# An S5 mixer without arithmetic on GpSimd, its setup rebuilt and its projection issued beside the setup

### Which function is being tuned?

```python
def s5_mixer(u, lam_re, lam_im, log_step, b_re, b_im, c_re, c_im, d, w_glu, b_glu, x0_re, x0_im):
    # 32 groups of 16 channels, each with 64 complex states
    lr = minimum(lam_re, -1e-4); li = lam_im; dt = exp(log_step)
    a = exp(lr * dt) * (cos(li * dt) + 1j * sin(li * dt))
    z = (a - 1) / (lr + 1j * li)
    bb = z * (b_re + 1j * b_im)
    x_t = a * x_{t-1} + bb @ u_t                 # an associative scan over t
    y = Re(c @ x_t) + d * u_t
    y = gelu(y)
    return y * sigmoid(y @ w_glu + b_glu), x_last

# in the layer:
h = rms_norm(x); q, f, i, g, u = split(h @ w_in_ab)
x = x + concat(hgrn2(q, f, i, g), s5(u)) @ w_out_ab
```

### What does the change do?

The input tables lose their zeros (two groups of 16 channels in one partition row no longer stand in a block of 32 that is half zero): 512 columns become 256. The small steps on 16 values run ahead of HGRN2, the parameter loads are issued in HGRN2's last tile, and so is the load of the projection's weights. B·a^d and C·a^d stand side by side in one tile `Z` of 2 x 512 and take each power in four VectorE instructions; ScalarE spreads them into the padded bf16 tables. The projection is issued around the diagonals, its 20 results taken out of PSUM by ScalarE and VectorE in turn, between the powers. GpSimd's part of the table E, of the rotation back and of gelu moves to VectorE, and the order of the gated output changes. The weights of the gated output are loaded after the last block sums, not after the last output.

```diff
+def sp_s5_early():                       # called in HGRN2's last tile
+    sp.wait_ge(H.kt_ok.at(g_last - 1, 1))
+    sp.wait_ge(ss_ok.at("h", g_last - 1))
+    sp.wait_ge(H.r_ps.at(g_last, 1))
+    for r in range(2):
+        sp(Y.dma_start(out=d_Bp[r][:], in_=I["s5_bp"][r]))...
+        Y.dma_start(out=d_bT[r][:], in_=I["s5_bT"][r])...
+        Y.dma_start(out=d_Z[0][:, r, 256:512], in_=I["s5_cT"][r])...
 def dve_s5_setup():
-    for v in range(4):
-        for c in range(4):
-            dve(V.tensor_tensor(d_dg[q % 4][:], ident[...].broadcast_to([P, 4, 128]), d_v[...], ALU.mult))
+    for v in range(4):
+        dve(V.tensor_tensor(d_dg[v % 2][:], d_I2[...].broadcast_to([P, 16, 64]), bc(a, 64), ALU.mult))
...
     for d in range(1, SB + 1):
-        dve(V.tensor_tensor(t0, C0[0][:], bc(are, 32), ALU.mult))          # 512 wide, all of these
-        tt(t1, C0[1][:], bc(aim, 32), ALU.mult)
-        dve(V.tensor_tensor(C1[0][:], t0, t1, ALU.add))
-        if d < SB:
-            dve(V.tensor_tensor(f0, W(d - 1, 0), d_az[:, 0, :], ALU.mult))
-            tt(f1, W(d - 1, 1), d_az[:, 1, :], ALU.mult)
-            dve(V.tensor_tensor(W(d, 0), f0, f1, ALU.subtract))
-            dve.wait_ge(Wp_ok.at(d))
-            dve(V.tensor_tensor(W(d, 1), d_p[0][:], d_p[1][:], ALU.add))
+        dve(V.tensor_tensor(Z1[:], Z0[:], d_Mre[...].broadcast_to([P, 2, 512]), ALU.mult))
+        dve(V.tensor_tensor(d_t1[:, 0, :], Z0[:, 1, :], d_Mim[:], ALU.mult))
+        dve(V.scalar_tensor_tensor(d_t1[:, 1, :], Z0[:, 0, :], -1.0, d_Mim[:], ALU.mult, ALU.mult))
+        dve(V.tensor_tensor(Z1[:], Z1[:], d_t1[:], ALU.add))
+        if 2 * d + 3 < len(u_groups):
+            dve_s5_u(2 * d + 3)
 def act_s5_setup():
...
     for d in range(SB + 1):
-        A.copy(s_W[r][:, d], d_Wf[d % 2][r][:])                            # two of 512
-        A.copy(s_CA[r][:, d - 1], d_Cf[d % 2][r][:])                       # two of 512
+        A.activation(s_W[r][:, d, :, 64 * h:64 * h + 64], Z[:, r, 0:256]..., AF.Copy, scale=s_half[:, h:h + 1])   # four of 256
+        A.copy(s_CA[r][hs, d - 1, :, 16 * h:16 * h + 16], wide(Z[hs, r, 256:512]))                              # four of 64 x 256
+        if 2 * d + 4 < len(u_groups):
+            act_s5_u(2 * d + 4)
 def pe_s5_setup():
     for v in range(4):
-        for c in range(4):
-            for m in range(4):
-                T.matmul(ps[32 * m:32 * m + 32, 128 * c:128 * c + 128], d_ones[:, :], d_dg[...][:, m, :])
+        pe_s5_u(v)
+        pe_s5_dg(v)
+    for k in range(4, len(u_groups)):
+        pe_s5_u(k)
     pe.wait_ge(bb_ok.at(1))
     pe.wait_ge(C16_ok.at(SB - 1))
...
 def dve_s5_E():                          # per doubling
-    dve(V.tensor_tensor(t, s_E[0][:, :, 0:m], br, ALU.mult))               # tp on GpSimd
+    dve(V.tensor_tensor(t, s_E[0][:, :, 0:m], br, ALU.mult))
+    dve(V.tensor_tensor(tp, s_E[1][:, :, 0:m], bi, ALU.mult))
...
-def pool_s5_back(i):
+def dve_s5_back(i):                      # the same six operations of 2 x 256
...
 def dve_s5():
     dve_s5_rot(0)
+    dve_s5_back(0)
     dve_s5_rot(1)
+    dve_s5_back(1)
...
     for ti in range(NU):
-        dve_s5_g(ti + 1)
-        dve_s5_post(ti)
+        dve_s5_cubic(ti + 1)
+        dve_s5_gated(ti, (0, 1))
+        dve_s5_gelu(ti + 1)
+        dve_s5_gated(ti, (2, 3))
         if ti >= 1:
             dve_s5_x(ti - 1)
 def pool_s5_load():
-    pool.wait_ge(y_ps.at(3, 3))
+    pool.wait_ge(V_ps.at(7))
 def act_program():
     act_hgrn_setup()
+    act_s5_small()
     act_hgrn()
 def dve_program():
     dve_hgrn_setup()
+    dve_s5_small()
     dve_hgrn()
```

More of the change, by code:

```diff
@@ L1645, in emit @@
     mix_buffers(H, ar, 1, F32, 2, 2)
+    h_spot = ar.spot
+    d_z = ar("s5_z", [P, 2, 16], F32)
+    d_ar = ar("s5_ar", [P, 2, 16], F32)
+    s_e8 = ar("s5_e8", [P, 2, 16], F32)
+    s_rho = ar("s5_rho", [P, 16], F32)
     H.wcol = lambda k, c0, m: H.w[:, k, c0:c0 + m]
@@ L1919, in pool_hgrn @@
                 pool_F(H, t - 1)
+            if not nx:
+                pool_s5_w()
             pool_unit(H, h_unit(t, 0))
@@ L2233, in emit @@
     s_ssm = ar("ssm", [P, 8], F32)
[L2234 to L2237, removed]
+    s_half = ar("half", [P, 2], F32)
+    if ar.at > h_spot["s5_z"]:
+        raise ValueError("the decays run into the block weights")
+    s_xst = nc.alloc_sbuf_tensor_at("s_xst", [P, 2, 16], F32, offset=h_spot["s5_z"])
+    s_a4 = d_ar
     ar = Arena(u_end)
@@ L2259, in emit @@
[L2259 to L2267, removed]
@@ L2268, in emit @@
-    d_cp = [ar(f"d_cp{r}", [P, 512], F32) for r in range(2)]
+    d_sq = ar("d_sq", [P, 32], F32)
+    if ar.at > h_spot["h_on16"] + 2048:
+        raise ValueError("the decays' scratch is longer than the buffer that it borrows")
+    ar = Arena(u_end)
+    d_Z1 = ar("d_Z1", [P, 2, 512], F32)
+    d_I2 = ar("d_I2", [P, 64], F32)
+    d_sel = ar("d_sel", [P, 32], F32)
+    if ar.at > h_spot["h_fg"]:
+        raise ValueError("the setup's scratch runs into the input weights")
+    ar = Arena(h_spot["h_bt"])
@@ L2269, in emit @@
+    d_Z = [ar("d_Z0", [P, 2, 512], F32), d_Z1]
+    d_bbc = ar("d_bbc", [P, 4, 16, 32], BF16)
+    d_bb16 = [d_bbc[:, r] for r in range(2)]
+    d_c016 = [d_bbc[:, 2 + r] for r in range(2)]
+    if ar.at > h_spot["h_sq16"] + 4096 or h_spot["h_sq16"] != h_spot["h_bt"] + 4096:
+        raise ValueError("the setup's first powers are not over dead buffers")
+    d_t1 = ar("d_t1", [P, 2, 512], F32)
+    d_Mre = ar("d_Mre", [P, 512], F32)
+    d_Mim = ar("d_Mim", [P, 512], F32)
     if ar.at > u_end + 8192 + 16384 + 8192:
@@ L2270, in emit @@
         raise ValueError("the setup's scratch runs into the weights")
+    ar = Arena(a0_at + 3 * 4 * TT)
+    d_Bp = [ar(f"d_Bp{r}", [P, 256], F32) for r in range(2)]
+    d_bT = [ar(f"d_bT{r}", [P, 256], F32) for r in range(2)]
+    if ar.at > a0_at + KD * 2 * 2048:
+        raise ValueError("the setup's inputs are not over the input weights of the even mixer")
+    d_dg = [ar("d_dg0", [P, 16, 64], F32), nc.alloc_sbuf_tensor_at("s_d_dg1", [P, 16, 64], F32, offset=h_spot["h_bt"] + 8192)]
+    if ar.at > u_end:
+        raise ValueError("the setup's scratch runs past the inputs")
@@ L2320, in emit, with pool_s5_w @@
     s5_wd = I["w_out_ab"].rearrange("k p n -> p k n")[:, 4:8, :]
+    def sp_s5_early():
[3 more added lines that the diff above has]
+        for r in range(2):
+            sp(Y.dma_start(out=d_Bp[r][:], in_=I["s5_bp"][r])).then_inc(*ld_s5.dma("Bp", r))
+            Y.dma_start(out=d_bT[r][:], in_=I["s5_bT"][r]).then_inc(*ld_s5.dma("bT", r))
+            Y.dma_start(out=d_Z[0][:, r, 256:512], in_=I["s5_cT"][r]).then_inc(*ld_s5.dma("cT", r))
+    def pool_s5_w():
+        pool.wait_ge(H.kt_ok.at(g_last - 1, 1))
+        pool.wait_ge(H.qt_ok.at(g_last - 1, 1))
+        pool(G.dma_start(out=s_w[:], in_=I["w_in_ab"].rearrange("k p n -> p k n")[:, :, 2048:2560])).then_inc(*ld_s5w.dma("w"))
     def sp_s5():
-        Y.dma_start(out=d_sm[:], in_=I["s5_sm"]).then_inc(*ld_s5.dma("sm"))
+        Y.dma_start(out=s_half[:], in_=I["s5_half"]).then_inc(*ld_s5.dma("half"))
         Y.dma_start(out=s_ssm[:], in_=I["s5_small"]).then_inc(*ld_s5.dma("ssm"))
[L2326 to L2329, removed]
+        sp.wait_ge(dg_ps.at(3))
+        sp.wait_ge(dset.at("a4"))
         sp.wait_ge(u_ps.at(len(tl512) - 1, 3))
@@ L2340, in bc, with act_s5_small @@
         return v.unsqueeze(2).broadcast_to([P, 16, n])
[L2342 to L2363, removed]
-            if d < SB:
[L2365 to L2372, removed]
+    def act_s5_small():
+        act.wait_ge(ld_s5.at("sm"))
         act(A.activation(d_dt[:], d_sm[:, 2, :], AF.Exp)).then_inc(*aset.done("dt"))
@@ L2400, in act_s5_setup @@
-        act.wait_ge(pset.at("mem"))
-        act.wait_ge(K_ps.at())
-        for m in range(4):
[L2403 to L2425, removed]
-        dve.wait_ge(ld_s5.at("cT", 1))
+    n_set = [0]
@@ new lines, in step, with tt, square, dve_s5_small @@
+    def step(ins):
+        n_set[0] += 1
+        dve(ins).then_inc(*dset.done(n_set[0]))
+        dve.wait_ge(dset.at(n_set[0]))
+    def tt(out, a, b, op):
+        step(V.tensor_tensor(out, a, b, op))
+    def square(re, im, sq):
+        dve(V.tensor_tensor(sq[:, 0:16], re, re, ALU.mult))
+        tt(sq[:, 16:32], im, im, ALU.mult)
+        step(V.scalar_tensor_tensor(im, re, 2.0, im, ALU.mult, ALU.mult))
+        tt(re, sq[:, 0:16], sq[:, 16:32], ALU.subtract)
+    def dve_s5_small():
+        dve.wait_ge(ld_s5.at("sm"))
@@ L2447, in dve_s5_setup @@
         step(V.reciprocal(d_den[:], d_den[:]))
-        zre, zim, are, aim = [d_v[:, v, :] for v in range(4)]
+        zre, zim, are, aim = d_z[:, 0, :], d_z[:, 1, :], d_ar[:, 0, :], d_ar[:, 1, :]
         dve.wait_ge(aset.at("mag"))
@@ L2473, in dve_s5_setup @@
-        for r, op in ((0, ALU.subtract), (1, ALU.add)):
-            dve(V.tensor_tensor(t0, d_bT[r][:], bc(zre, 32), ALU.mult))
-            tt(t1, d_bT[1 - r][:], bc(zim, 32), ALU.mult)
```

(216 more changed lines are left out.)

188 lines of the change are left out of this document (61 added, 127 removed).

### What does the profiler show before the change?

The page is one execution under the profiler, slowest core; times in us unless marked ns, Lnnn a source line. Parts: engine busy times, 40 slices in busy tenths (PEclk is TensorE's granted clock), DMA queues, the critical chain, the costliest instruction groups (busy, mean ns, idle before and its releaser), DMA issues.

```text
span 2773.0 us, 39439 instructions; the slowest of 8 cores (2752.8 to 2773.0 us)
## 1 busy us (share of the span) xinstructions
PE 2158.7 (78%) x14868; PEld 1159.1 (42%) x14868; DVE 1834.0 (66%) x3292; ACT 1359.6 (49%) x2547; POOL 682.1 (25%) x1307
## 2 busy tenths in 40 slices
PE   4788406237579889999997889885779989999994
PEld 2665303123334334444443656564334434444441
DVE  3666594775233488988897565553233598898896
ACT  3676323123332385555554565653243465555555
POOL 1344263551011022122221222321111022212210
PEclk9888757668799999999998999997889999999997
DMA  9111200021699332033125221116695222202103
GB/s 197 41 52 41 43 0 5 1 39 19 101 155 121 52 57 34 14 46 46 24 31 82 68 61 54 54 31 99 104 146 77 51 46 46 38 9 46 24 1 136
DMA packets 157231, 159.01 MB, mean 57 GB/s; under 512 B 9184, under 2 KB 127600, under 8 KB 157040
## 3 DMA queue, kind: packets, MB, share of 16 engines
q0 software_dynamic: 97296, 101.25, 26.0%
q1 hardware_dynamic: 59744, 55.24, 6.8%
HBM read 229.68 MB, written 28.02 MB: 93 GB/s over the span
## 4 chain that ended last, share of the span: by engine, by line
PE 50%; DVE 27%; ACT 10%; issue 6%; DMA 3%; POOL 3%; SPq 0%; DVEq 0%; POOLq 0%; ACTq 0%
PE bank L463 11%; PE bank L1219 8%; PE bank L480 6%; DVE s_cc L558 5%; PE bank L983 4%; PE bank L830 4%; PE bank L1619 3%; DVE s_x L578 3%; DVE s_cc L560 3%; PE bank L1264 3%; PE bank L325 2%; ACT s_x_sq L307 2%; DVE s_x_h L333 1%; DVE s_c_S L1359 1%; PE bank L2555 1%
## 5 line engine op out<-in xcount | busy, mean ns | idle before, releaser
L463 PE MATMUL bank<-s_f_h,s_wup 128*128 128x512 bf16 (+1 forms) x3520 | 662.8, 348 | 44.8 <-DVE s_x L578 42.7
L463 PEld LDWEIGHTS bank<-s_f_h,s_wup 128*128 128x128 bf16 x3520 | 302.8, 99 | 398.3 <-DVE s_x L578 51.3
L527 ACT COPY s_ext<-bank 128x512 f32<-128x512 f32 (+1 forms) x440 | 222.5, 506 | 301.7 <-PE bank L463 301.4
L480 PE MATMUL bank<-s_yb,s_wdn 128*128 128x512 bf16 (+1 forms) x1760 | 334.9, 346 | 28.4 <-ACT s_cc L530 24.4
L558 DVE SCALAR_TENSOR_TENSOR s_cc<-s_ext,s_cw,s_cc 128x512 f32<-128x512 f32 (+1 forms) x440 | 287.3, 653 | 72.5 <-ACT s_cc L530 65.6
L530 ACT ACTIVATE s_cc<-bank,s_cb,s_cw 128x512 f32<-128x512 f32 (+1 forms) x440 | 312.4, 712 | 0.0
L560 DVE SCALAR_TENSOR_TENSOR s_cc<-s_ext,s_cw,s_cc 128x512 f32<-128x512 f32 (+1 forms) x440 | 289.7, 658 | 15.6
L436 POOL COPY s_tail<-s_ext 128x2 f32<-128x2 f32 x352 | 119.1, 338 | 711.6 <-ACT s_ext L527 711.1
L578 DVE TENSOR_TENSOR s_x<-s_x,bank 128x512 f32<-128x512 f32 (+1 forms) x480 | 246.9, 586 | 0.0
L480 PEld LDWEIGHTS bank<-s_yb,s_wdn 128*128 128x128 bf16 x1760 | 150.1, 99 | 204.5 <-ACT s_cc L530 33.6
L538 ACT ACTIVATE s_sa<-s_cc 128x512 f32<-128x512 f32 (+1 forms) x220 | 122.1, 555 | 121.6 <-DVE s_cc L560 121.6
(11 more groups left out here) (414 smaller groups left out, 3523.4 us busy)
## 6 DMA issues: line engine op xcount, KB each, us to landing
s_wup<-ffn_up POOLq DMA_DIRECT2D x20, 1024.0 KB, 13.6
s_x_kt<-kTc POOLq DMA_DIRECT2D x32, 512.0 KB, 13.2
s_x_vt<-vc POOLq DMA_DIRECT2D x32, 512.0 KB, 13.2
s_wdn<-ffn_dn POOLq DMA_DIRECT2D x10, 1024.0 KB, 21.9
s_x<-xT SPq DMA_DIRECT2D x8, 1024.0 KB, 26.8
s_wkv<-wkv POOLq DMA_DIRECT2D x8, 1024.0 KB, 23.0
s_c_sl<-st_gla SPq DMA_DIRECT2D x32, 256.0 KB, 3.2
gla_s<-s_c_sl SPq DMA_DIRECT2D x32, 256.0 KB, 2.3
```

Of the source, the lines that this page charges most:

```text
L463: i = pe(T.matmul(ps[:, :n], f_wup[r][:, k, half, 128 * j:128 * j + 128], f_h[ti][:, k, :], start=(k == 0), stop=(k == KD - 1)))
L480: i = pe(T.matmul(ps[:, :n], f_wdn[r][:, j, 128 * oc:128 * oc + 128], f_yb[si % 2][:, j, :n], start=(j == 0), stop=(j == gs - 1)))
L527: act(A.copy(ev[:, :, 2:L + 2], pv)).then_inc(*ext_ok.done(l, si, j, half))
```

### How fast was the old version?

| | |
|---|---|
| time, median (lowest) | 2771.79 us (2769.27 us) |
| profiled execution, its own time | 2774.76 us |
| its span on the slowest core | 2773.0 us (all cores 2752.8 to 2773.0 us) |
| busy: PE, DVE, ACT, POOL | 2158.7, 1834.0, 1359.6, 682.1 us |
| chain that ended last, by engine | PE 50%, DVE 27%, ACT 10%, issue 6%, DMA 3%, POOL 3% |
| mean granted clock of the cores | 0.880 to 0.887 |

### What was predicted before the run?

VectorE was taken to bound the kernel where the change acts. Savings of 86 + 4 - 12 + 23 = 101 us (setup, table E, rotation, gated output), less 2 us for small steps, gave 2673 us, range 2648 to 2706 us.

### What happened to the run time?

The kernel now needs 3.6% less time.

The change takes the kernel from 2770.99 to 2671.19 us (medians): ratio 0.9643, 95% interval 0.9629 to 0.9658, 99.8 us less. The forecast was 2673 us. Some executions, of most of the kernels here, were disturbed and took over 80 us longer; ratios and the times given for the experiments leave them out.

What follows compares the result with a forecast made beforehand.

Steps and rivals of the forecast that it cites:

- the S5 setup: From the even mixer's end to table E: 143 us before, 57 us forecast after the change, 86 us saved.
- about 14 us remain for four wide diagonals and the first powers: Start of the S5 setup: with transfer and small steps moved into the even mixer, only about 14 us stay before the powers.
- powers and block products: In the S5 setup: eight power steps of 4.7 us each, 38 us, projection beside them, then 5 us of block products.
- The rotation stage: Stage after table E: six more operations per pair add 33 us to VectorE; after reliefs, net 12 us lost.
- The scans: In the rotation stage: 1.04 us in the mean beside GpSimd, should fall towards 0.65 us.
- The y updates: In the rotation stage: these were to shrink too, as part of the relief; no separate size given.
- the last 8 us of GpSimd: In the rotation stage: GpSimd's last 8 us were to go, as part of the relief.
- The gated output: Last S5 stage, 87 us: GpSimd's product and a stretched cubic leave the relay, VectorE's work makes 64 us, 23 us saved.
- The 2 us taken off for the small steps: At the start: 2 us deducted from the 101 us sum of savings for small steps.
- strongest way to no gain: ScalarE's narrow copies and half-clock projection make the setup 85 us, rotation loses 30 us: 2720 us; chance of within 2% 0.06.

### Why was the prediction right, and where its terms missed?

The main cause of the 99.8 us is the S5 setup, from the end of HGRN2 to the table of rotations: 142.9 us before, 57.7 after, 85.2 us less. The forecast said 86 for it, and 2673 us for the whole against 2671.2 measured. The total is right, in part by luck: inside it single terms missed by 3 to 8 us in both directions and nearly cancelled.

**The setup.** The forecast was that the projection (29 us on TensorE), the parameter transfer (12 us) and the small steps (8 us) would leave the chain and the powers would halve. With the projection put back behind the setup the kernel took 22 us more; with parameters and small steps put back behind HGRN2, 14 us more. The powers took 34.0 us, forecast 38, before 67.2. Their cause has two parts: the kernel before with its powers given to VectorE alone took 11 to 12 us less, with powers of 54.0 us, so 13 us were the price of sharing with GpSimd; the greater part, 23 us, came with one vector of tables without zeros, which halves the values for each step. That split rests on two runs with other surroundings, so it is a reading of their stages, not one run of its own. In the stage itself the projection is worth 21.9 us, the early parameters and small steps 15.4, the end of the sharing 13.2 and the tables 23.3; the remaining 11 of the 85 us, fewer diagonals and shorter transfers among them, no run isolates.

**A step that failed: "about 14 us remain for four wide diagonals and the first powers".** It was 21.9 us. Two VectorE copies of 256 values took 3.27 and 3.67 us beside GpSimd's fills of zeros. With the fills begun behind the copies they took 0.29 us, the way was 15.6 us, and the kernel 5 to 12 us faster still. Removing GpSimd's arithmetic had not removed its contention; a fill is enough for a copy. The Trainium skill's page "SBUF — State Buffer", section "Who interferes with whom", has this case: a VectorE copy in a 2-port mode, one that also uses the ports shared with GpSimd, and a GpSimd instruction exclude each other, and whichever was issued first holds the shared ports for its whole instruction; an instruction with two SBUF inputs contends with a GpSimd instruction that reads SBUF, not with one that only writes. The traces agree: the first copy ended 0.15 us behind the fill that it met, and the 1,024-value product of two SBUF tensors kept its 1222 ns beside a fill, but groups of 512-value ones took 1640 ns in the mean beside GpSimd's products (684 to 693 ns without them).

**The powers and block products were over-priced.** The forecast took 4.7 us for each of eight steps; they are 4.2 us in the mean: two of the instructions wait for nothing, and such start 0.60 us apart though each shows 0.69 us. The block products, priced at 5 us, ran beside the last power and left 1.8 us. Together these two made up for 7 of the 7.9 us of the diagonals.

**The rotation stage was forecast as a loss, 12 us, and was one, 14.9 us.** With the rotation back on GpSimd again, the stage fell from 126.0 to 112.6 us and the kernel to 2660.2 us. The scans did fall to 0.67 us as expected. But two of the forecast's reliefs failed. The y updates, the additions of the output into u, were to shrink and kept their length (1146 ns before, 1134 after): GpSimd had not been their cause. And the last 8 us of GpSimd, taken off whole, gave about 1 us: behind the last rotation back VectorE now waits 4.2 us for TensorE's output matmuls, and from the end of the last scan to the end of the stage it is 16.8 us, 4.1 of them the rotation back, where it was 13.6. What filled the gap was not forecast: an addition of two SBUF tensors fell from 1215 to 684 ns and a product from 1495 to 426 ns, 6 us in all. That this sum came near 12 us is luck; that VectorE bounds the stage, and that six more instructions a pair outweigh the relief, is shown.

**The gated output, forecast -23 us, measured -24.6 us.** The reason given was half of it. GpSimd's product (4.50 us, against 2.29 us on VectorE) and the cubic stretched beside it (2.94 us) were in the relay, but with the product alone back on GpSimd in the new order the stretch took 74.6 us, not 87.5. The remaining 12.9 us are left to the new order, which no run has alone; the weights, loaded earlier as well, had landed in time before.

**The start.** The 2 us taken off for the small steps were a fair size on three cores compared one to one (0.4 to 1.3 us later at the end of HGRN2). On the slowest core after it was 6.3 us against the slowest before, part of it a later arrival of x, whose transfer is issued behind one more small one.

**The other side.** The forecast's strongest way to no gain was a setup of 85 us, from a projection at half clock and narrow copies on ScalarE. It did not come: the setup shows a granted clock of 0.87 in the mean, and 1.00, the 2.4 GHz level, from 345 to 375 us, and ScalarE was busy 33 of 57 us. TensorE was busy 36 of these 57 us, against 39 of 143 before, when the clock was 0.63.

### What carries over to other kernels?

Judge the move of an engine's work stage by stage: the same move paid in the setup (13 us of its stage) and the gelu (12 us), where work passes from hand to hand, and cost 13 us in the rotation stage, where VectorE already was the bound. Before moving work, look for columns that are zeros and for a long matmul block with nothing that it must wait for; here those gave more. And when GpSimd's arithmetic is gone, place its fills too: a short copy that meets one takes as long as the rest of the fill.
